# Three stacked transformer blocks in fp32: dense gated layers with stationary weights, and another order of work around the experts and at the head

## What was changed

Dense layers: 128 units of weights are stationary, 256 tokens move, so the units come out with units on the partitions, and no transposes follow. The per-token scale of the norm, before given to the activation function as a per-partition number, is now spread along the free axis by a small product once per layer and multiplied in by VectorE. Experts: the table of gate weights is made during the seventh and eighth expert; each output row is multiplied by its gate and split into high and low parts, and 64 matmuls with a table of zeros and ones sum the tokens. The chunks of zeros are gone; the branch is now around the rest of the program, with the rest written out once for each way. At the head the wait for the loads is ordered by use, and the transposes no longer wait for the first split. The wait for the last store is on GpSimd in place of ScalarE.

```diff
 def dense_pe(T, k, u):
...
+    def products(f, c, m, kts):
+        for kt in kts:
+            ins = times(T, k.ps[:, 4 + f, m * SEQ:(m + 1) * SEQ], weights(k, c, kt * CW + m * P, P),
+                        (high[:, kt, 0:SEQ], low[:, kt, 0:SEQ]), m == 0 and kt == 0, kt == KT - 1,
+                        skip_group_check=True)
+        return ins
...
+    wait_split(T, flow, c0 + 1)
+    products(1, c0 + 1, 0, range(KT))
+    T.e.wait_ge(*T.next(k.s["diagonal"]))
+    for t in range(NT):
+        ins = T.e.matmul(k.ps[:, 6, t * P:(t + 1) * P], k.const("tril")[:, P - 1:P].to_broadcast([P, P]),
+                         scale_rows(k)[1][:, t, :], start=True, stop=True)
+    T.tell(ins, k.s["scale_spread"])
+    products(1, c0 + 1, 1, range(KT)).then_inc(flow.used, 1)
+    with k.nc.Fori(0, FG - 1, engines=(ENG.PE,)) as i:
+        T.e.wait_ge(flow.acted, i * 2 + (22 * u + 1))
+        up(0, c0 + 2, i)
+        wait_split(T, flow, c0 + 3, i)
+        down(0, c0 + 3, i)
+        down(1, c0 + 3, i).then_inc(flow.used, 1)
+        T.e.wait_ge(flow.acted, i * 2 + (22 * u + 2))
+        up(1, c0 + 4, i)
 def dense_act(A, k, u):
...
+    with k.nc.Fori(0, FG - 1, engines=(ENG.Activation,)) as i:
+        parts(0, i)
+        silu(1, i)
+        skip_split(A, k, flow, c0 + 2 + AHEAD, i)
+        parts(1, i)
+        silu(0, i + 1)
+        skip_split(A, k, flow, c0 + 3 + AHEAD, i)
+        skip_split(A, k, flow, c0 + 4 + AHEAD, i)
 def dense_dve(V, k, u):
...
+    def scale(f, i, c):
+        V.e.wait_ge(flow.used, i * RING + c + 1)
+        V.e.tensor_tensor(places[:, f, :], sums[:, f, 0, :], spread, ALU.mult).then_inc(flow.act_turned, 1)
...
+    with k.nc.Fori(0, FG - 1, engines=(ENG.DVE,)) as i:
+        scale(1, i, c0 + 1)
+        parts(0, i)
+        skip_split_low(V, k, flow, c0 + 2 + AHEAD, i)
+        gate(1, i)
+        parts(1, i)
+        scale(0, i + 1, c0 - 1)
+        skip_split_low(V, k, flow, c0 + 3 + AHEAD, i)
+        gate(0, i + 1)
+        skip_split_low(V, k, flow, c0 + 4 + AHEAD, i)
 def moe_pe(T, k, flow, c0, u0, read=None):
...
-    T.e.wait_ge(*T.next(flow.weighted))
-    for g in range(NEXP * NT):
-        ins = T.e.transpose(ps[:, 4 + g // 4, ...], m.weighted[:, g, :], k.const("ident"))
-    T.tell(ins, flow.w_turned)
-    T.e.wait_ge(*T.next(flow.spread_made))
...
-    T.e.wait_ge(flow.kept, NEXP)
-    for t in range(NT):
+    T.e.wait_ge(*T.next(flow.spread_made))
+    for e in range(NEXP):
+        T.e.wait_ge(*T.next(flow.part_low))
         for half in range(2):
-            for e in range(NEXP):
-                ins = T.e.matmul(ps[:, 2 * t + half, :], m.spread[:, e, t * P:(t + 1) * P],
-                                 m.outs[:, e * D + half * 512:e * D + (half + 1) * 512],
-                                 start=(e == 0), stop=(e == NEXP - 1))
+            for t in range(NT):
+                for n, part in enumerate(out_parts(k, e)):
+                    ins = T.e.matmul(token_sums(k, half, t), m.spread[:, e, t * P:(t + 1) * P],
+                                     part[:, 4 * half:4 * half + 4, :], start=(e == 0 and n == 0),
+                                     stop=(e == NEXP - 1 and n == 1))
...
 def moe_act(A, k, flow, c0, u0, read=None):
+    for e in range(1, NEXP):
+        if e >= 2:
+            A.e.wait_ge(*A.next(flow.product))
+        if e == NEXP - 1:
+            A.e.wait_ge(flow.used, c0 + MOE_CHUNKS)
+        rows(e, m.rows(e) if e < NEXP - 1 else out_sums(k, e))
 def moe_dve(V, k, flow, c0, u0, gates, place, read=None):
+    def rows(e, src):
+        high, low_part = out_parts(k, e)
+        V.e.wait_ge(*V.next(flow.part_high))
+        V.tell(V.e.scalar_tensor_tensor(low_part, src, m.gate[:, e:e + 1], high.bitcast(F32), ALU.mult, ALU.subtract),
+               flow.part_low)
 def tensor_program(k):
-    T.e.wait_ge(k.s["first"], 48)
     block1_pe(T, k)
-    block2_pe(T, k)
-    block3_pe(T, k)
+    more = block2_pe(T, k)
+    over = T.other_way()
+    with k.nc.If(more == 0):
+        after_experts_pe(T, k)
+        block3_pe(T, k)
+    with k.nc.Else():
+        moe_again_pe(over, k)
+        after_experts_pe(over, k)
+        block3_pe(over, k)
 def sync_program(k):
...
-    sp.wait_ge(k.main.split, 2 * part)
-    with k.nc.If(overflow(k, ENG.SP) > 0):
-        stream_part(k, k.again, k.moe_at, part, k.moe_at)
-        sp.wait_ge(k.again.split, 2 * (MOE_CHUNKS + AHEAD))
-    stream_part(k, k.main, part, k.n_chunks, 0)
+    with k.nc.If(more == 0):
+        stream_part(k, k.main, part, k.n_chunks, 0)
+        store_rows_sync(k)
+    with k.nc.Else():
+        stream_part(k, k.main, k.moe_at, k.n_chunks, -AHEAD - MOE_CHUNKS)
 def first_products(T, k, sem, bank):
-    wait_split(T, k.main, c)
-    if sem is not None:
+    if sem is None:
+        T.e.wait_ge(k.s["x_last"], 16)
+        turn_last(T, k, 0)
+        turn_last(T, k, 1)
+    else:
         T.e.wait_ge(sem, T.passed[sem.num] - 1)
-    turn_last(T, k, 0)
+        turn_last(T, k, 0)
+    T.e.wait_ge(k.main.split, 2 * c + 1)
```

More of the change, by code:

```diff
@@ L520, in deferred_act @@
     turn_act(A, k, TWO, 4, k.xT[0][:, 4:8, :], gain, at=6, k0=4)
-    if sem is not None:
+    if start:
+        A.e.wait_ge(k.s["x_last"], 16)
+    else:
         A.e.wait_ge(*A.next(sem, last))
@@ L630, in meta_parts_dve, with gated_pe @@
     V.tell(V.e.tensor_tensor(low, scaled_rows, high.bitcast(F32), ALU.subtract), k.s["meta_parts"])
-def gated_pe(T, k, flow, nt, x, c0, u, y, between=None, first=None, last=None):
+def gated_pe(T, k, flow, x, c0, u, y, between):
     ps = k.ps
@@ L645, in up @@
         wait_split(T, flow, c, i)
[L646 to L649, removed]
+        for kt in range(KT):
+            ins = times(T, ps[:, 4 + f, 0:CW], x(kt), weights(k, c, kt * CW, CW), kt == 0, kt == KT - 1)
         ins.then_inc(flow.used, 1)
@@ L659, in down @@
         T.e.wait_ge(flow.act_low, i * 2 + (22 * u + f + 1))
[L660 to L663, removed]
-        return ins
[L666 to L671, removed]
+        for half in range(2):
+            ins = times(T, y(half), (high[:, f, 0:P], low[:, f, 0:P]), weights(k, c, f * D + half * 512, 512),
+                        False, False, skip_group_check=True)
+        return ins
+    up(0, c0)
+    between(0)
     up(1, c0 + 1)
@@ L702, in activate @@
             A.e.wait_ge(flow.acted, more * 2 + (22 * u + f - 1))
[L703 to L708, removed]
+        A.e.activation(silu[:, f, 0, :], hidden[:, f, 0, 0, :], ACT.Silu).then_inc(flow.silu, 1)
     def parts(f, i):
@@ L732, in gated_act, with gated_dve @@
     split(A, k, flow, c0 + 3 * FG - 1 + AHEAD)
[L733 to L738, removed]
+    between(1)
+def gated_dve(V, k, flow, c0, u, split, between):
+    ps, n = k.ps, P
     act, silu = k.area(SWI, 2, NT, P), k.area(SWI + 512, 2, NT, P)
@@ L789, in dense_pe @@
 def dense_pe(T, k, u):
     high, low = k.xT
-    def first():
[L794 to L805, removed]
-        return ins
@@ L808, in last @@
[L808 to L819, removed]
+    flow, c0 = k.main, T.chunk
@@ new lines, in dense_pe @@
+    acts = hidden_of(k)[2]
+    sem, parts = k.s["added"], k.s["parts_low"]
+    def products(f, c, m, kts):
[4 more added lines that the diff above has]
+        return ins
+    def first():
+        T.e.wait_ge(flow.split, 2 * c0 + 1)
+        T.e.wait_ge(sem, T.passed[sem.num] - 1)
+        turn_last(T, k, 0)
+        T.e.wait_ge(parts, T.passed[parts.num])
+        products(0, c0, 0, range(4))
+        T.e.wait_ge(sem, T.passed[sem.num])
+        turn_last(T, k, 1)
+        products(0, c0, 1, range(4))
+        wait_split(T, flow, c0)
+        for b in range(2):
+            T.e.wait_ge(*T.next(parts))
+            for m in range(2):
+                ins = products(0, c0, m, range(4 + 2 * b, 6 + 2 * b))
+        ins.then_inc(flow.used, 1)
@@ new lines, in up, with sums, down @@
+    def up(f, c, i=0):
+        wait_split(T, flow, c, i)
+        for m in range(2):
+            ins = products(f, c, m, range(KT))
+        ins.then_inc(flow.used, 1)
+    def sums(f, t, half, c, stop=False):
+        return times(T, k.ps[:, 2 * t + half, :], tuple(part[:, f, t * P:(t + 1) * P] for part in acts),
+                     weights(k, c, f * D + half * 512, 512), False, stop, skip_group_check=True)
+    def down(f, c, i):
+        T.e.wait_ge(flow.act_low, i * 2 + (22 * u + f + 1))
+        for t in range(NT):
+            for half in range(2):
+                ins = sums(f, t, half, c)
+        return ins
@@ new lines, in last @@
+    def last(t, half, c):
+        sums(0, t, half, c)
+        return sums(1, t, half, c, True)
+    first()
+    T.e.wait_ge(k.s["zero_made"], 1)
+    for b in range(4):
+        open_bank(T, k, b)
+    wait_split(T, flow, c0 + 1)
[4 more added lines that the diff above has]
+                         scale_rows(k)[1][:, t, :], start=True, stop=True)
@@ L820, in dense_pe @@
+    T.tell(last(0, 0, c), k.s["ffn_made"])
+    T.tell(last(1, 0, c), k.s["ffn_made"])
```

(196 more changed lines are left out.)

279 lines of the change are left out of this document (166 added, 113 removed).

## The program it belongs to

```python
def swiglu(h, w1, w3, w2):                       # dense layer, F = 2816; in block 2 and at the end of block 3
    return (jax.nn.silu(h @ w1) * (h @ w3)) @ w2

def moe_swiglu(h, router_w, w1, w3, w2):         # 8 experts, each token goes to 2
    logits = jnp.einsum('nd,de->ne', xt, router_w)
    top_val, top_idx = lax.top_k(logits, 2)
    gates = jax.nn.softmax(top_val, axis=-1)
    ...
    y_rows = lax.map(expert_block, ...)          # swiglu of the rows that chose the expert
    contrib = y_sorted * gate_flat[order][:, None]
    out = jax.ops.segment_sum(contrib, sorted_token, num_segments=n_tok)
...
gate = jax.nn.sigmoid(rms_norm(h, ln_ple[i]) @ ple_gate[i])   # follows the experts (and the dense layer)
h = h + gate * (p[i] @ ple_proj[i])
```

## Baseline

| | before |
|---|---|
| median of 3 runs | 2055.23 us |
| profiled execution, its own time / its span | 2054.95 / 2053.5 us |
| TensorE busy | 1941.5 us, 95% |
| VectorE busy | 1399.5 us, 68% |
| ScalarE busy | 1224.5 us, 60% |
| mean granted TensorE clock | 0.974 |
| read from HBM | 448.95 MB, 221 GB/s over the span |
| chain that ended last | PE 69%, DVE 12%, issue 8%, ACT 8%, DMA 3% |

### Profiler output for the unedited kernel

How to read it: one execution, slowest core, us unless ns; L and a number is a source line. 1 busy time by engine, 2 the same in 40 slices (tenths; PEclk the granted TensorE clock), 3 DMA queues, 4 the chain that set the end, 5 groups by cost and what they waited for, 6 DMA issues and landing times.

```text
span 2053.5 us, 38415 instructions
## 1 busy us (share of the span) xinstructions
PE 1941.5 (95%) x13371; PEld 1742.7 (85%) x13371; DVE 1399.5 (68%) x2160; ACT 1224.5 (60%) x2091; POOL 48.0 (2%) x85
## 2 busy tenths in 40 slices
PE   7989889899999989999999999999999798999997
PEld 6859789799989878888889888889897697879997
DVE  4565566754556778888888888888886465655445
ACT  6535455444456567777777777777775465445444
POOL 1000000000000000000000000000000021200000
PEclk9979999999999989999999999999999899999999
DMA  7516243455546549898989898989997242225552
GB/s 272 181 62 213 95 141 118 137 182 179 179 145 208 165 148 350 314 343 313 350 308 353 305 345 305 346 314 351 324 344 288 99 158 81 66 86 171 182 178 89
DMA packets 128854, 451.24 MB, mean 220 GB/s; under 512 B 15118, under 2 KB 20142, under 8 KB 128512
## 3 DMA queue, kind: packets, MB, share of 16 engines
q1 hardware_dynamic: 120496, 437.83, 61.7%
q10 hardware_dynamic: 8272, 12.25, 1.8%
HBM read 448.95 MB, written 4.22 MB: 221 GB/s over the span
## 4 chain that ended last, share of the span: by engine, by line
PE 69%; DVE 12%; issue 8%; ACT 8%; DMA 3%; ACTq 0%; DVEq 0%; SPq 0%
PE ps L259 20%; PE ps L260 19%; PE ps L261 19%; DVE low L244 5%; ACT high L235 4%; DMA ring<-in_stream 3%; PE ps L1015 2%; PE ps L998 1%; PE ps L2611 1%; DVE work L745 1%; PE ps L2575 1%; PE ps L393 1%; PE ps L919 1%; PE ps L655 1%; DVE xT_low L2657 1%
## 5 line engine op out<-in xcount | busy, mean ns | idle before, releaser
L244 DVE TENSOR_TENSOR low<-ring,high 128x1024 fp32r<-128x1024 f32 x832 | 984.8, 1222 | 248.4 <-ACT high L235 244.6
L259 PE MATMUL ps<-high,xT_high 128*128 128x256 f32 (+1 forms) x3256 | 961.4, 295 | 24.6 <-DVE xT_low L325 13.2
L235 ACT CAST high<-ring 128x1024 fp32r<-128x1024 f32 x832 | 840.2, 1054 | 180.9 <-PE ps L261 164.2
L260 PE MATMUL ps<-low,xT_high 128*128 128x256 f32 (+1 forms) x3256 | 941.4, 289 | 0.0
L261 PE MATMUL ps<-high,xT_low 128*128 128x256 f32 (+1 forms) x3256 | 937.8, 288 | 0.0
L259 PEld LDWEIGHTS ps<-high,xT_high 128*128 128x128 f32 x3256 | 615.6, 189 | 47.5 <-DVE xT_low L325 15.4
L260 PEld LDWEIGHTS ps<-low,xT_high 128*128 128x128 f32 x3256 | 617.4, 190 | 12.2
L261 PEld LDWEIGHTS ps<-high,xT_low 128*128 128x128 f32 x3256 | 615.5, 189 | 9.7
L259 PE MATMUL ps<-high,smallT_high 128*128 128x512 f32 (+2 forms) x582 | 243.7, 419 | 10.8 <-DVE smallT_low L750 6.2
L261 PE MATMUL ps<-high,smallT_low 128*128 128x512 f32 (+2 forms) x582 | 226.4, 389 | 0.0
L260 PE MATMUL ps<-low,smallT_high 128*128 128x512 f32 (+2 forms) x582 | 225.9, 388 | 0.0
(11 more groups left out here) (329 smaller groups left out, 1171.6 us busy)
## 6 DMA issues: line engine op xcount, KB each, us to landing
ring<-in_stream SPq DMA_DIRECT2D x832, 512.0 KB, 5.5
bias_rows<-bias_line ACTq DMA_DIRECT2D x2, 1536.0 KB, 14.3
wide<-in_wide_rows ACTq DMA_DIRECT2D x5, 512.0 KB, 5.4
work<-bias_rows ACTq DMA_DIRECT2D x2, 1024.0 KB, 11.0
h<-in_x SPq DMA_DIRECT2D x2, 512.0 KB, 4.9
work<-bias_rows ACTq DMA_DIRECT2D x2, 512.0 KB, 6.7
consts<-in_consts ACTq DMA_DIRECT2D x1, 869.0 KB
work<-in_p ACTq DMA_DIRECT2D x2, 256.0 KB, 3.2
```

The costliest lines, as they stand in the source:

```text
L235: A.e.copy(k.high[:, slot, cols], k.ring[:, slot, cols]).then_inc(flow.high_made, 1)
L244: V.e.tensor_tensor(k.low[:, slot, cols], k.ring[:, slot, cols], k.high[:, slot, cols].bitcast(F32), ALU.subtract).then_inc(flow.split, 1)
L259: T.e.matmul(out, x[0], w[0], start=start, stop=False, **more)
L260: T.e.matmul(out, x[0], w[1], start=False, stop=False, **more)
```

## On the chip

The kernel now needs 1.2% less time.

The changed kernel took 2029.78 us (median of four runs, 2029.63 to 2032.89) against 2054.51 us for the kernel before (now four runs, 2053.47 to 2059.28): a ratio of 0.9879, 95% interval 0.986 to 0.9897, or 24.7 us (21 to 29) less. The forecast was 2021 us with a range of 2006 to 2035.

What follows compares the result with a forecast made beforehand. The prediction took TensorE to bound the kernel nearly everywhere the change acts. From 2055 us it took 11 (dense layers), 19 (behind the experts) and 2 (head) to 2023 us, then 2 for a warmer clock: 2021 us, range 2006 to 2035.

Steps and rivals of the forecast that it cites:

- the stretch behind the experts: From the sums to the gate layer's first product: that product comes near 1600 us instead of 1618.0 us, minus 19 us.
- a warmer clock: Behind the experts: a warmer clock takes another 2 us, from 2023 to 2021 us.
- 17 us for the sums: Behind the experts: 64 fp32r matmuls at 0.23 us are 15 us, counted as 17 us because two buffers must be refilled.
- 5.5 us from their end to the first product: Behind the sums: adds and transposes partly overlap, chunks are already split, the branch falls through; first product some 5.5 us later.
- 0.14 us for each of 44 transposes a layer: Dense layers: removing the transposes saves 6.3 us per layer, 12.6 us for two.
- the 1 us forecast: Dense layers: the spread of the scale and a longer chain at the layer's start give back about 1 us each.
- 11 us had been forecast: Both dense layers: transposes saved less what is given back, net minus 11 us; VectorE's added operation fits its idle time.
- The experts were to come out even: Experts: two to three us saved at their start, about as much added to the last two by transposes, gates and rows.
- The head was to give 2 us: Head: transposes no longer wait 4.35 us for a split, but its first half is still needed; about minus 2 us.
- The wait for the last store: End of the kernel: the changed wait for the last store brings nothing.
- The way to slower: Dense loop: TensorE waits for VectorE's 2.36 us split twice in each of 20 passes, plus 94 us, 2115 us; slower: 0.03.

## Afterwards

### Why the prediction was right in kind and 9 us too low

**The main cause is the stretch behind the experts.** The forecast said that the sums, the branch and the wait for the next chunk's split would shrink so that the gate layer's first product came 19 us earlier, and that a warmer clock would give 2 us. From the last down product to that product the kernel took 41.1 us before and 22.9 us after, 18.3 us less, and the layer that follows another 3.1 us less (granted clock 0.89 against 1.00). That is 21 of the 24.7 us. It has three parts:

- Split rows summed by 64 fp32r matmuls take 18.2 us where 32 fp32 ones took 27.7 us; with the fp32 sums put back the kernel took 2039.7 us, 9.9 us more than 2029.8. By the trace a true fp32 product of 512 columns takes 0.87 us against 0.23 us in fp32r, 3.7 times as long. The Trainium skill, page "FP8 and Floating Point Precision", section "TensorE Precision Notes", gives a true fp32 product four passes through the array, which roughly agrees.
- The branch cost 4.5 us. TensorE stood still for 5.3 us behind the sums; with the branch, its flag and its body left out of the kernel before it waited 0.8 us there. In the trace 0.9 us of the difference are the reading of the flag and what follows it, and 3.6 us the compare-and-branch itself, during which the DMA queues moved only instructions. The Trainium skill, page "Runtime: NRT & Kernel Launch", section "Instruction fetch mechanics", says that a taken branch to a page that isn't at hand stalls the engine until it is fetched; the instruction packets in the stall agree.
- A wait of 4.3 us for a split stayed when the branch alone was taken out (4.6 us) and is gone in the changed kernel. There the next chunks are split before the experts end, as no chunks of zeros stand in the ring; no run changes this alone, so what removed the wait is argued and not shown.

The size was in part luck. The forecast's own terms, 17 us for the sums and 5.5 us from their end to the first product, lead from 1578.8 to 1601.3 us and so to 17.6 us less than the 1618.9 of the trace; they were rounded to 1600 us and 19 us. The sums took 1.2 us longer than forecast, since TensorE waited three times for the next rows, and what follows them 2.2 us less (3.3 us). The clock's part is luck too: in two other kernels the same gap of 1.84 us ahead of this layer was followed by a granted clock of 0.93, and the layer took 1 us longer.

**The transposes were priced too high.** The forecast took 0.14 us for each of 44 transposes a layer, 12.6 us for both, by giving them all the time that the matmuls' pace left over in a window of 121 us. A pass of the loop fell from 17.40 to 17.04 us (the same in seven passes of the last layer), 0.36 us for four transposes or 0.09 us each, 7.9 us for both layers. What was left over per pass beyond that belongs to the products: the forecast had those of 256 columns 0.116 us apart, and they start 0.119 us apart in both kernels; 96 of them and 24 of 0.234 us fill the 17.04 us. What the layer gives back was about 0.8 us each by subtraction, near the 1 us forecast: 0.36 us for the spread of the scale, and a last pass in which one wait of 2.41 us stands for two of about 1 us. Net, 6.3 us came and 11 us had been forecast. The 6.3 us are stage lengths, mean of three kernels with transposes against three without: 3.4 us in the first dense layer and 2.9 us in the second.

**The experts were to come out even and lost 4 us.** This is the step that failed outright: the forecast had two to three us saved at their start and as much added to the last two experts. The start was won as thought, and a little more by the clock: the banks of the sums are opened 8.3 us behind the first gather instead of 9.4 us, and the next 7.3 us ran at a granted clock of 1.00 (second row, the changed kernel) where the kernel before had 0.77 (first row):

```profile
738.70:746.00 7.30, 7.30 (x46) 6.96 (x47) 2.65 (x3) 3.62 (x5) 0.00 (x0) 0.77 0.41 136
```

```profile
731.40:738.70 7.30, 7.30 (x59) 6.96 (x60) 3.40 (x8) 3.90 (x8) 0.00 (x0) 1.00 0.46 146
```

But the same work costs more at the start of the last expert than it did ahead of the first: that expert took 107.1 us instead of 101.5 us, and the seventh 105.9 us instead of 104.8 us. The 5.6 us are 1.6 us for TensorE's 16 transposes, 3.1 us of waiting, and the rest, about 1 us, the clock. The waiting is what the forecast left out: gates, table and rows stand ahead of the next split on VectorE's queue, and VectorE is busy for 714 of 839 us in the experts of the kernel before. The spread (1.3 us), the table (2.1 us) and the first rows (1.3 us) held the split back, TensorE stood still for 2.9 us, and the granted clock fell. The changed kernel's windows there:

```profile
1478.00:1482.00 4.00, 1.09 (x9) 0.88 (x7) 4.00 (x7) 2.17 (x4) 0.00 (x0) 0.95 0.06 16
1482.00:1488.00 6.00, 6.00 (x28) 4.90 (x28) 5.29 (x7) 3.64 (x5) 0.00 (x0) 0.75 0.91 255
```

With the table made one expert earlier that wait was 0.85 us, but two of 0.9 and 0.7 us followed it; the clock stayed at 1.00, the last expert took 105.5 us, and the kernel took 2025.5 us, 4.3 us less than the changed one. About 2 us of this can be traced to the experts.

**Head and end.** The head was to give 2 us and gave 3.7 us up to the first product. Of that, 1 us was gone again by 160 us, and all four kernels with the new head were slower in this stretch than the two with the old one (145.5 to 148.7 us against 143.7 and 144.9 us); no run isolates why. The wait for the last store, moved to GpSimd, was taken to bring nothing; from the issue of that store to the end of the span it was 3.6 us before and 4.4 us after. The other kernels that wait on GpSimd took 4.3 us, and one more that waits on ScalarE 3.9 us.

**The way to slower** that the forecast named, VectorE's split of a chunk inside the chain of every dense pass, didn't come about: in 121 us of the first dense layer TensorE shows no idle time, since the down product and the other half's up product cover the chain.

The two misses, 4.7 us in the dense layers and 4.0 us in the experts, are about the 8.8 us between the forecast and the median; that the rest (head, end, and the stretches between) cancels so nearly is chance.

### What to carry to other kernels

A small instruction priced by what is left over after the large ones are subtracted takes on the error of their pace: 3 ns on each of 668 products were 2 of the 4 us that the forecast gave to 28 transposes. Work that is moved off an idle head into a full stage is paid again there if it stands ahead of what the bottleneck waits for in some engine's queue; with the table alone made one expert earlier the kernel lost about 2 us less, and a place behind the split is untried. And where an engine idles with no releaser just behind a branch, look at the branch in the engine's own queue and whether only instruction queues move data. Reading the flag early and letting the likely way fall through left no stall at the branch here.

### What the runs showed of the hardware

- A branch past the body of all eight experts cost TensorE 4.5 us, once: 3.62 us for the compare-and-branch, the rest for the reading of its flag. The Trainium skill, page "Advanced Engine Details and Errata", section "Control Flow Timing", gives a compare-and-branch about 108 ns; the jump in the kernel before took over thirty times that, the branch that falls through in the changed kernel 79 ns.
- Gaps of TensorE can cost twice. After 9.5 us of idle time within 11.5 us the granted clock of the next 28 us was 0.89, and after 2.9 us it was 0.75 over 6 us. After the same gap of 1.84 us it stayed 1.00 in two kernels and was 0.93 over the next 25 us in two others, so such a gap can go either way.
- Stationary weights with 256 tokens moving ran at the pace of stationary tokens with 256 columns moving: in 121 us of the dense layer such matmuls started 0.119 us apart on average in either kernel, with no idle time.
- Kernels differ by 1 to 4 us in stages that no edit touched (the experts took 852.4 us in the changed kernel and 856.5 us with the former dense layers). The median of four runs tells differences of 4 us only roughly; over shorter stages, of about 200 us, three traces of either kind agreed within 1.6 us and told 3 us.
